# Prompt attention scores from half-row operands in three terms instead of stacked full-row operands in two

## What was changed

Query and key parts are split in place: one operation over all 128 rows makes the hi parts of both sides, and one the lo parts. A tile of scores becomes three matmuls over its side's 64 rows (hi by hi, hi by lo, lo by hi), and TensorE issues them for the two sides of a step in turn. Short tiles take two matmuls for each of four heads, against keys that hold zeros in the other side's rows, instead of one for each of eight. A pair waits for both of its score banks before its first matmul, and the short tile of a step is issued after the pair rather than in tile order.

```diff
-class Stack:
+class Splits:
-    def queries(self, side, src, dst):
-        own, other = rows_of(side), rows_of(1 - side)
-        self.hi.append((dst[own], src))
-        self.lo.append((dst[other], src, dst[own], len(self.hi)))
-
-    def keys(self, side, src, hi, lo):
-        own, other = rows_of(side), rows_of(1 - side)
-        self.hi += [(hi[own], src), (hi[other], src)]
-        self.lo += [(part, src, hi[own], len(self.hi)) for part in (lo[own], lo[other])]
+    def split(self, src, hi, lo):
+        self.hi.append((hi, src))
+        self.lo.append((lo, src, hi, len(self.hi)))
...
-                    if j in shorts:
-                        for h, (q, both) in enumerate(t.heads):
-                            o = S(j).rearrange("p (part h n) -> p part h n", part=2, n=32)[:, :, h, :]
-                            pe.matmul(o, q, both, start=h == 0, stop=False, skip_group_check=True)
...
-                        pe.matmul(S(j)[:, 0:n], t.q, t.keys[0][:, 0:n], start=True, stop=False, skip_group_check=True)
-                        pe.matmul(S(j)[:, 0:n], t.q, t.keys[1][:, 0:n], start=False, stop=False, skip_group_check=True)
...
+                def pair_scores(pair):
+                    for j in pair:
+                        wait_scores(j)
+                    for i, (top_q, top_k) in enumerate(((0, 0), (0, 1), (1, 0))):
+                        for j in pair:
+                            t, n = tiles[j], max(tiles[j].n, 2 * P)
+                            pe.matmul(S(j)[:, 0:n], t.q[top_q], t.keys[top_k][:, 0:n], start=i == 0, stop=False,
+                                      skip_group_check=True)
+                    for j in pair:
+                        c0, w, rhs = tiles[j].bias
+                        pe.matmul(S(j)[:, c0:c0 + w], c.ident_big[:, :], rhs, start=False, stop=True,
+                                  skip_group_check=True).then_inc(scored, 1)
+                def short_scores(j):
...
+                    for h, ((q_hi, q_lo), keys) in enumerate(t.heads):
+                        pe.matmul(by_part[:, :, :, h, :], q_hi, keys, start=h == 0, stop=False, skip_group_check=True)
+                        pe.matmul(by_part[:, 0, :, h, :], q_lo, keys[:, 0], start=False, stop=False, skip_group_check=True)
...
+                        pair = [j for j in steps[n] if j not in shorts]
+                        if pair:
+                            pair_scores(pair)
                         for j in steps[n]:
-                            scores(j)
+                            if j in shorts:
+                                short_scores(j)
...
-            for side in range(2):
-                for i in range(4):
-                    stacks.queries(side, projT[rows_of(side), i, 0:SEQ], a_q2[2 * i + side])
-                stacks.keys(side, projT[rows_of(side), 6, 0:SEQ], a_k2[2 * side], a_k2[2 * side + 1])
+            for i in range(4):
+                stacks.split(projT[:, i, 0:SEQ], *a_q[i])
+            stacks.split(projT[:, 6, 0:SEQ], *a_k)
...
+            def section_splits(a, q2, k2):
+                splits = Splits()
+                for i in range(4):
+                    splits.split(projT[:, 4 * a + i, 0:SEQ], *q2[i])
+                for b, slab in enumerate((10, 12)):
+                    splits.split(projT[:, slab + a, 0:SEQ], *k2[b])
+                return splits
```

More of the change, by code:

```diff
@@ L1539, in _, with wait_scores @@
             def _(pe):
-                def scores(j):
-                    t = tiles[j]
+                def wait_scores(j):
                     if j >= 4:
@@ L1545, in scores @@
                         pe.wait_ge(late_set, len(late.lo))
-                    if j in shorts:
-                        for h, (q, both) in enumerate(t.heads):
-                            o = S(j).rearrange("p (part h n) -> p part h n", part=2, n=32)[:, :, h, :]
-                            pe.matmul(o, q, both, start=h == 0, stop=False, skip_group_check=True)
[L1550 to L1553, removed]
-                        pe.matmul(S(j)[:, 0:n], t.q, t.keys[0][:, 0:n], start=True, stop=False, skip_group_check=True)
-                        pe.matmul(S(j)[:, 0:n], t.q, t.keys[1][:, 0:n], start=False, stop=False, skip_group_check=True)
-                        c0, w, rhs = t.bias
-                        last = pe.matmul(S(j)[:, c0:c0 + w], c.ident_big[:, :], rhs, start=False, stop=True,
-                                         skip_group_check=True)
@@ L1559, in scores @@
-                    last.then_inc(scored, 1)
+                def pair_scores(pair):
[10 more added lines that the diff above has]
+                                  skip_group_check=True).then_inc(scored, 1)
@@ new lines, in short_scores @@
+                def short_scores(j):
+                    t = tiles[j]
+                    wait_scores(j)
+                    by_part = S(j).rearrange("p (part s h n) -> p part s h n", part=2, s=2, n=32)
+                    for h, ((q_hi, q_lo), keys) in enumerate(t.heads):
+                        pe.matmul(by_part[:, :, :, h, :], q_hi, keys, start=h == 0, stop=False, skip_group_check=True)
+                        pe.matmul(by_part[:, 0, :, h, :], q_lo, keys[:, 0], start=False, stop=False, skip_group_check=True)
+                    pe.matmul(by_head(S(j)[:, 0:256]), c.ident_big[:, :], t.bias, start=False, stop=True,
+                              skip_group_check=True).then_inc(scored, 1)
@@ L2122, in _ @@
                 pool.wait_ge(outm, 1)
-                keys = Stack()
+                keys = Splits()
                 for a in range(2):
                     for side in range(2):
-                        keys.keys(side, k_cmpT[rows_of(side), 32 * a:32 * a + NCMP_P],
-                                  kc2[:, 0, 2 * a + side, 0:NCMP_P], kc2[:, 1, 2 * a + side, 0:NCMP_P])
+                        keys.split(k_cmpT[rows_of(side), 32 * a:32 * a + NCMP_P],
+                                   kc2[rows_of(side), 0, 2 * a + side, 0:NCMP_P], kc2[rows_of(side), 1, 2 * a + side, 0:NCMP_P])
                 keys.fill_hi(pool.tensor_copy, kc_stacked, 0, len(keys.hi))
@@ L2320, in program @@
             reuse_semaphores(c)
[L2321 to L2324, removed]
-            for side in range(2):
-                for i in range(4):
-                    stacks.queries(side, projT[rows_of(side), i, 0:SEQ], a_q2[2 * i + side])
-                stacks.keys(side, projT[rows_of(side), 6, 0:SEQ], a_k2[2 * side], a_k2[2 * side + 1])
+            slots = idle_slots(c)
+            a_q, a_k = [slots[2 * i:2 * i + 2] for i in range(4)], slots[8:10]
+            stacks = Splits()
+            for i in range(4):
+                stacks.split(projT[:, i, 0:SEQ], *a_q[i])
+            stacks.split(projT[:, 6, 0:SEQ], *a_k)
             stage_prepare(c, projT, stacks, kikT)
@@ L2344, in program @@
             stage_attend_prompt(c, "a_att", *prompt_tiles(1, [(
-                lambda i, s, qb: a_q2[2 * i + s][:, qb * P:(qb + 1) * P],
-                lambda a, s: a_k2[2 * s:2 * s + 2],
+                lambda i, s, qb: [q[rows_of(s), qb * P:(qb + 1) * P] for q in a_q[i]],
+                lambda a, s: [k[rows_of(s)] for k in a_k],
                 lambda a, s, k: v_rows[:, k, rows_of(s)],
@@ L2430, in program @@
             slots = idle_slots(c)
[L2432 to L2445, removed]
+            def section_splits(a, q2, k2):
[5 more added lines that the diff above has]
+                return splits
+            q2_first, k2_first = [[x[:, 4 + i, 0:SEQ] for x in (c.x_hi, c.x_lo)] for i in range(4)], [slots[0:2], slots[2:4]]
+            stacks = section_splits(0, q2_first, k2_first)
             v_cmp_s = projT[:, 14:18, :].rearrange("p k n -> p (k n)")[:, 0:2 * DEC_B * P]
@@ L2498, in program @@
             till_samples = ExitStack()
[L2499 to L2502, removed]
+            more = till_samples.enter_context(nc.sbuf_tensor("more_stacks", [P, 6, SEQ], F32R))
+            slots += [more[:, e, :] for e in range(6)]
+            c_q2 = q2_first + [slots[4 + 2 * i:6 + 2 * i] for i in range(4)]
+            c_k2 = k2_first + [slots[12:14], slots[14:16]]
+            c_q = lambda i, s, qb: [q[rows_of(s), qb * P:(qb + 1) * P] for q in c_q2[i]]
             c_gate = lambda branch: (lambda i, s, qb: gate(i, qb)[:, s, branch:branch + 1])
-            kc = lambda a, s: kc2[:, :, 2 * a + s, :]
             short = lambda a, qb: Short(
-                [(c_q(4 * a + h, s, qb), kc(a, s)) for s in range(2) for h in range(4)],
+                [([q[:, qb * P:(qb + 1) * P] for q in c_q2[4 * a + h]], kc2[:, :, 2 * a:2 * a + 2, :]) for h in range(4)],
                 c.cmp_bf[:, qb * 32:qb * 32 + 32].rearrange("p (a n) -> p a n", a=1).broadcast_to([P, 8, 32]),
@@ L2509, in program @@
             stage_attend_prompt(c, "c_att", *prompt_tiles(2, [
-                (c_q, lambda a, s: c_k2[8 * a + 2 * s:8 * a + 2 * s + 2],
+                (c_q, lambda a, s: [k[rows_of(s)] for k in c_k2[2 * a]],
```

(4 more changed lines are left out.)

## What the kernel has to compute

```python
# layer a, for the prompt
s = jnp.einsum('btghd,btkgd->btghk', qg, k_sel) * HEAD_DIM ** -0.5
p = masked_softmax(s, (top_val > -jnp.inf)[:, :, None, None, :])
o = jnp.einsum('btghk,btkgd->btghd', p, v_sel)
# layer c: compressed keys, chosen blocks, window
s_c = jnp.einsum('btghd,bngd->btghn', qf, k_cmp.astype(F32)) * scale
s_s = jnp.einsum('btghd,bgtkd->btghk', qf, k_s) * scale
s_w = jnp.einsum('btghd,bsgd->btghs', qf, kw_span.astype(F32)) * scale
o = g[..., 0:1] * o_c + g[..., 1:2] * o_s + g[..., 2:3] * o_w
```

## The kernel as it stood

| what | value |
|---|---|
| median of three runs | 1713.98 us (1709.58 to 1716.23) |
| the profiled execution's own time | 1711.71 us |
| its span | 1710.1 us |
| mean granted TensorE clock | 0.936 of full speed |
| TensorE matmuls busy | 1556.2 us (91%) |
| VectorE busy | 786.3 us (46%) |
| ScalarE busy | 625.8 us (37%) |
| GpSimd busy | 333.2 us (19%) |

### One profiled run, no edit

How to read it: one execution, slowest core, us unless ns; L and a number is a source line. 1 busy time by engine, 2 the same in 40 slices (tenths; PEclk the granted TensorE clock), 3 DMA queues, 4 the chain that set the end, 5 groups by cost and what they waited for, 6 DMA issues and landing times. The chain is left out here.

```text
span 1710.1 us, 31332 instructions
## 1 busy us (share of the span) xinstructions
PE 1556.2 (91%) x12367; PEld 1455.4 (85%) x12369; DVE 786.3 (46%) x1520; ACT 625.8 (37%) x1241; POOL 333.2 (19%) x419
## 2 busy tenths in 40 slices
PE   7999297999999999999994689996899999999997
PEld 6999166999999999988994567774799999999996
DVE  4478573432323323345525686673453333232334
ACT  3532472342222212245524675663334222222212
POOL 2600531420000002130006244440141000000220
PEclk9999588899999999989996889998889999999997
DMA  5532002223332332213326103003222222233221
GB/s 158 139 87 53 15 2 66 84 64 90 92 86 86 90 102 85 80 38 75 87 67 174 57 28 126 2 2 99 75 75 74 86 86 86 86 95 97 85 68 53
DMA packets 246153, 132.43 MB, mean 77 GB/s; under 512 B 41076, under 2 KB 243944, under 8 KB 245864
## 3 DMA queue, kind: packets, MB, share of 16 engines
q1 hardware_dynamic: 242184, 124.24, 25.3%
q0 software_dynamic: 3872, 6.91, 1.4%
HBM read 124.81 MB, written 10.43 MB: 79 GB/s over the span
## 5 line engine op out<-in xcount | busy, mean ns | idle before, releaser
L222 PE MATMUL ps<-x_hi,w_hi 128*128 128x272 f32 x2224 | 466.2, 291 | 14.5 <-DVEq L845 4.2
L226 PE MATMUL ps<-x_hi,w_lo 128*128 128x272 f32 x2224 | 463.4, 290 | 0.0
L224 PE MATMUL ps<-x_lo,w_hi 128*128 128x272 f32 x2224 | 461.9, 289 | 0.0
L232 ACT ACTIVATE w_hi<-w_raw 128x1024 fp32r<-128x1024 f32 (+1 forms) x179 | 199.6, 1115 | 569.8 <-PE ps L226 561.2
L239 DVE TENSOR_TENSOR w_lo<-w_raw,w_hi 128x1024 fp32r<-128x1024 f32 (+1 forms) x167 | 223.8, 1340 | 337.1 <-ACT w_hi L232 337.1
L222 PEld LDWEIGHTS ps<-x_hi,w_hi 128*128 128x128 f32 x2224 | 352.9, 190 | 20.0 <-issue 7.2
L224 PEld LDWEIGHTS ps<-x_lo,w_hi 128*128 128x128 f32 x2224 | 353.0, 190 | 0.0
L226 PEld LDWEIGHTS ps<-x_hi,w_lo 128*128 128x128 f32 x2224 | 350.3, 191 | 0.0
L222 PE MATMUL ps<-h_hi,w_hi 128*128 128x272 f32 x704 | 146.0, 289 | 0.0
L226 PE MATMUL ps<-h_hi,w_lo 128*128 128x272 f32 x704 | 145.8, 289 | 0.0
L224 PE MATMUL ps<-h_lo,w_hi 128*128 128x272 f32 x704 | 145.2, 288 | 0.0
(11 more groups left out here) (461 smaller groups left out, 2225.3 us busy)
## 6 DMA issues: line engine op xcount, KB each, us to landing
w_raw<-in_ffn_w_gate SPq DMA_DIRECT2D x44, 512.0 KB, 3.7
w_raw<-in_ffn_w_up SPq DMA_DIRECT2D x44, 512.0 KB, 3.6
w_raw<-in_ffn_w_down SPq DMA_DIRECT2D x32, 704.0 KB, 4.3
w_raw<-in_ab_w_in SPq DMA_DIRECT2D x17, 512.0 KB, 4.0
w_raw<-in_c_w_in SPq DMA_DIRECT2D x13, 512.0 KB, 3.6
w_raw<-in_c_w_in SPq DMA_DIRECT2D x16, 256.0 KB, 3.3
w_raw<-in_c_w_out SPq DMA_DIRECT2D x32, 128.0 KB, 2.8
w_raw<-in_ab_w_in SPq DMA_DIRECT2D x10, 256.0 KB, 3.7
```

The lines of the kernel that those rows point to most:

```text
L222: pe.matmul(out, c.w_hi[:, slot, k, :], x_hi[:, k0 + k, cols], start=first, stop=False)
L224: pe.matmul(out, c.w_hi[:, slot, k, :], x_lo[:, k0 + k, cols], start=False, stop=False)
L226: last = pe.matmul(out, c.w_lo[:, slot, k, :], x_hi[:, k0 + k, cols], start=False, stop=end)
L232: return act.activation(c.w_hi[:, slot, 0:kt, :], c.w_raw[:, slot, 0:kt, :], ACT.Copy, scale=scale)
```

## A guess before measuring

The prediction took TensorE's issue order to set most of the length of layer c's attention. Its terms, 9 + 2 - 2 + 3 + 3 = 15 us off, gave 1699 us, expected between 1686 and 1717.

## Measured

New time over old: 0.9912, so faster.

The kernel after takes 1696.08 us (median of seven runs, 1691.93 to 1700.71) where the kernel before, run beside it, takes 1709.85 us (1707.28 to 1716.23): a ratio of 0.9912, 95% interval 0.9894 to 0.9931, about 15 us less (the two medians are 13.8 us apart). The profiled execution took 1694.62 us.

A forecast was written before the change was run, and what follows sets the result against it.

The forecast's parts named there:

- was to lose 0.25 us at 512 columns, 0.2 at 384 and 0.05 at 256: Layer c's attention: a pair's four full-row matmuls become six overlapping half-row ones, three slots instead of four; about 9 us less.
- the step from slots to time: Layer c's attention: TensorE, busy 171.91 of 185.00 us, sets most of the length by its issue order.
- the forecast's smaller rival: Whole kernel: freed TensorE time becomes waiting on VectorE and ScalarE, near 1709 us; no chance of its own given.
- Layer a's attention was to gain 2 us: Layer a's attention: same structure, a quarter of layer c's pairs, four at each width; about 2 us less.
- About 3 us of the splits were to lie ahead of the convolution chain: Layer a: hi operations shrink from 12 to 5, each near 0.56 us on ScalarE; about 3 us less before the chain.
- Ten operations were to leave each of ScalarE and VectorE in layer c's attention: Layer c's attention: fewer split operations on both engines, mostly hidden by TensorE; counted as 3 us less.
- were to give back 2 us: Short tiles in the attentions: they pass more columns, costing about 2 us of the gain.
- The strongest way to the other side: Scores of both attentions: row halves do not overlap, 32 us more, less 6 for splits, about 1740 us; slower overall 0.12.
- 9 + 2 - 2: Scores: 9 us off layer c's pairs, 2 off layer a's, 2 given back by the short tiles.
- 3 + 3: Splits: 3 us off ahead of layer a's convolution chain, 3 us off in layer c's attention.

## Looking back

### Why the prediction was right in its sum and wrong in its terms

The prediction gave 1699 us, faster; it came out at 1696.08. The main cause of the gain is that the split operations, which cut queries and keys into a rounded part and a remainder, became half as many and twice as tall; that the scores became shorter is the smaller part. With the split operations of before put back, and the new scores kept, the kernel took 1707.61 us, a ratio of 0.9975 to the kernel before instead of 0.9912. So about 10.8 of the 15 us go with the splits (6.8 to 14.7 by the two intervals) and 4.3 with the scores (2.1 to 6.3). The two stages where splits run say much the same: with them put back, the stage ahead of layer a's attention took 6.4 us more and layer c's attention 5.3, though part of the 5.3 is a lower granted clock.

- **A pair, the score tiles of two heads that lie in the two row halves ("sides"), was to lose 0.25 us at 512 columns, 0.2 at 384 and 0.05 at 256, about 9 us in layer c.** The slots were right: 1.24 to 1.01 us at 512, 1.00 to 0.85 at 384 and 0.77 to 0.67 at 256 (medians of the pairs in the second half of layer c's attention). What failed in part is the step from slots to time, that TensorE's issue order sets the length. In that second half, where no split runs in either kernel and the granted clock was 1.00 in both, TensorE's busy time fell by 4.30 us, near the half of 9 forecast, and the time by 3.10. The rest became waiting: TensorE's waits for the transposed tiles that ScalarE moves grew from 2.5 to 3.3 us, and one of 0.6 us on VectorE came in. To that extent the forecast's smaller rival, that TensorE's time turns into waits on VectorE and ScalarE, was true.
- **Layer a's attention was to gain 2 us, as a quarter of the same structure.** It gained nothing: from the first to the last row maximum 34.6 us before, 35.1 after. The structure is not the same: the mask there covers all columns of a tile and not 128, and a pair at 512 columns went from 1.50 to 1.34 us, one at 384 from 1.17 to 1.06, one at 256 from 0.83 to 0.78, which I estimate at 1.4 us for the stage, with four pairs at each of four widths, two of them 256. That did not come out as time either. In the last two of the four blocks of queries, at a granted clock of 1.00 in both kernels, the time went from 20.43 to 20.27 us; in the first two it rose from 14.16 to 14.84, at clocks of 0.56 and 1.00 before and 0.54 and 0.96 after. VectorE's selection of the sample keys, which is woven between the tiles, is not the reason: with it moved behind the attention, the blocks after the first took 27.5 us before and 27.8 after, at clocks of 1.00 and 0.99. That both sides' scores now end together and wait for both banks remains a suspicion: TensorE stands 0.65 us before a pair in the first block, waiting for ScalarE's exponential. No run isolated it.
- **About 3 us of the splits were to lie ahead of the convolution chain, in the stage before layer a's attention.** The mechanism was right and the term too small. The stage fell from 34.4 to 27.4 us, and was 33.8 again with the old splits. The prediction priced only ScalarE's part: the first convolution product on ScalarE starts 4.8 us after the stage's first operation instead of 7.1, 2.3 us. It overlooked GpSimd, which ended the stage with four lo splits in a row, 4.9 us, and now has one of 1.26 us. The last 1 us of the 7 lies in the chain between and was not traced.
- **Ten operations were to leave each of ScalarE and VectorE in layer c's attention; TensorE hides most, 3 us.** With them put back the attention grew by 5.3 us (165.3 to 170.6), 3.8 of it in the first half, where they run. 1.5 lie in the second half, where none runs, at a granted clock of 0.98 instead of 1.00, and are not shown to be theirs; 2.4 lie in the block of queries behind most of them, at 0.93 instead of 1.00. In the kernel before, VectorE was busy 18.90 and TensorE 19.72 of the 21.90 us of the second block of queries, and in the kernel after 13.12 and 18.71 of 20.50, which suggests that VectorE's queue was not hidden there.
- **Short tiles, those of the compressed keys, were to give back 2 us.** They cost nothing: four heads with two matmuls take as long as eight with one, 0.89 us up to the mask in the first short tile of both kernels (972.73 to 973.62, and 967.64 to 968.53).
- **The strongest way to the other side was that row halves do not overlap, 1740 us.** They do. With both sides forced into one half the kernel took 1748.94 us, so the rival's condition was false and its price about right; part of it is the granted clock, 0.68 instead of 0.90 in layer a's attention, which the rival had not counted.

Terms too high and terms too low met in the right sum: 9 + 2 - 2 forecast for the scores against 4.3 measured, 3 + 3 for the splits against 10.8. It also counted from 1713.98 us, while the kernel before took 1709.85 beside the kernel after. That the sum came out is luck; that both causes act, and which way, was foreseen.

### What to carry to other kernels

Count what a change of layout removes on the engines that prepare the operands, stage by stage and up to the last engine to finish, before counting TensorE's slots: an operation on 64 rows cost here as much as one on 128, so halving their number was worth its whole time where such operations stood in a row at the end of a stage (four of them, 4.9 us, became one of 1.26, and the stage ended 3.7 us sooner for it). More terms over half the rows paid here only because the other half was busy at the same time. Without that the three terms, even with the cheaper splits, made the kernel about 2% slower than the one with two full-row terms, by slots and by a lower granted clock together.

### What the runs showed of the hardware that was not expected

- TensorE's overlap of two row halves does not need the matmuls to be issued in turn. With three of side 0 issued and then three of side 1, six matmuls at 512 columns took 0.90 us, as with the sides in turn (0.89). Had the second side's first waited for the first side's third to start, five slots of 0.27 us, 1.3 us, would have passed. The Trainium skill, page "TensorE: Matmul & The Clock Gate", section "Part 3: Packing small matmuls — row/col tiling", states that matmuls start and end in program order. The trace agrees with that section of the Trainium skill that matmuls in different row groups run concurrently; it does not bear out the order for this run, where two matmuls start at 1131.55 us and the six end as early as in turn. The records do not name the bank, so which two they are is inferred from the times.
- The granted clock, a mean over stretches at 1.2 and 2.4 GHz, went down with the row half that stood idle. With both sides in one half it was 0.68 in layer a's attention, where TensorE was busy 53.13 of 53.40 us; in the kernel after it was 0.90, with TensorE busy 34.26 of 35.80. Over whole executions the mean was 0.920 to 0.927 in the four of that run and 0.932 to 0.940 in the seven of the kernel after. What of this is the idle half and what the longer stage was not taken apart.
